# The causal mask of the softmax heads: added by VectorE, or accumulated into the logits by TensorE

## What was changed

VectorE's addition of the mask goes. In its place TensorE makes a third product for each head of a unit, identity times mask matrix over the last 128 columns of the head, accumulated in PSUM onto the two others. It uses all 128 rows of the array. VectorE's maxima then read the finished sums.

```diff
@@ -931,8 +931,6 @@
                     dve.wait_ge(logits[l], u + 1)
                     n = NC // len(heads)
                     s3 = bank(SBANK[u], len(heads), n)
-                    cm = causal[:, :].unsqueeze(1).to_broadcast([P, len(heads), P])
-                    link(V.tensor_tensor(s3[:, :, n - P:n], s3[:, :, n - P:n], cm, ALU.add))
                     c0 = t * NH + heads[0]
                     V.tensor_reduce(nmax[:, c0:c0 + 2 * len(heads) - 1:2], s3, AX, ALU.max, negate=True).then_inc(nmax_ready[l], 1)
 
@@ -1316,7 +1314,9 @@
                         for o, r, hd in both:
                             T.matmul(o, qT[r, hd // 2, t * P:(t + 1) * P], kT[r, hd // 2, 0:n], start=True, stop=False)
                         for o, r, hd in both:
-                            last = T.matmul(o, pick[r, hd, :], negc[r, 0:n], start=False, stop=True)
+                            T.matmul(o, pick[r, hd, :], negc[r, 0:n], start=False, stop=False)
+                        for o, r, hd in both:
+                            last = T.matmul(o[:, n - P:n], ident[:, :], causal[:, :], start=False, stop=True)
                             if i == len(some) - 1:
                                 last.then_inc(logits[l], 1)
```

## The program it belongs to

```python
    def attend_block(args):
        q_blk, c_blk, start = args
        logits = jnp.einsum('bhqd,bkhd->bhqk', q_blk, k, preferred_element_type=jnp.float32) * scale
        logits = logits + c_blk[..., None] - c[:, :, None, :]
        q_pos = start + jnp.arange(Q_BLOCK, dtype=jnp.int32)
        causal = k_pos[None, :] <= q_pos[:, None]
        probs = jax.nn.softmax(jnp.where(causal, logits, -jnp.inf), axis=-1)
        return jnp.einsum('bhqk,bkhd->bqhd', probs.astype(v.dtype), v)
```

## Where the time went without the edit

| | before |
|---|---|
| median of 3 runs | 1723.66 us (1721.26 to 1723.95) |
| span of the profiled execution | 1706.9 us (no own device time is recorded beside it) |
| TensorE matmul (PE) busy | 1582.4 us, 93% |
| TensorE weight load (PEld) busy | 1336.9 us, 78% |
| VectorE (DVE) busy | 1289.7 us, 76% |
| ScalarE (ACT) busy | 1018.1 us, 60% |
| mean granted TensorE clock | 0.960 of full speed |
| chain that ended last, by engine | PE 85%, DVE 10%, ACT 3%, issue 1% |

### Profiler output for the unedited kernel

How to read it: one execution, slowest core, us unless ns; L and a number is a source line. 1 busy time by engine, 2 the same in 40 slices (tenths; PEclk the granted TensorE clock), 3 DMA queues, 4 the chain that set the end, 5 groups by cost and what they waited for, 6 DMA issues and landing times.

```text
span 1706.9 us, 21438 instructions
## 1 busy us (share of the span) xinstructions
PE 1582.4 (93%) x8127; PEld 1336.9 (78%) x8127; DVE 1289.7 (76%) x1084; ACT 1018.1 (60%) x853; POOL 14.5 (1%) x35
## 2 busy tenths in 40 slices
PE   5997799998799778999999999999999999999975
PEld 5986688886698667888888888888888888888864
DVE  5976444445597656898888988889889888988863
ACT  4546243434354625667767777677776767677642
POOL 3000000000000000000000000000000000000000
PEclk9998899999899888999999999999999999999987
DMA  8430355554344035999999999999999999999930
GB/s 249 149 125 24 109 195 193 178 180 138 101 149 137 24 105 201 369 378 328 373 370 327 377 339 359 374 342 357 374 345 356 374 339 358 377 335 365 374 133 25
DMA packets 203166, 439.70 MB, mean 258 GB/s; under 512 B 12072, under 2 KB 31088, under 8 KB 203120
## 3 DMA queue, kind: packets, MB, share of 16 engines
q1 hardware_dynamic: 197040, 437.32, 72.6%
q10 hardware_dynamic: 6080, 1.74, 0.5%
HBM read 437.98 MB, written 1.05 MB: 257 GB/s over the span
## 4 chain that ended last, share of the span: by engine, by line
PE 85%; DVE 10%; ACT 3%; issue 1%; ACTq 0%; POOL 0%; DVEq 0%; POOLq 0%
PE bank L1192 25%; PE bank L1194 25%; PE bank L1193 25%; PE bank L1469 2%; DVE wlo L753 2%; PE bank L1500 1%; PE bank L1187 1%; PE bank L1265 1%; DVE uTl L803 1%; ACT work L502 1%; PE bank L1482 1%; PE bank L1483 1%; ACT work L579 0%; DVE work L798 0%; PE bank L1328 0%
## 5 line engine op out<-in xcount | busy, mean ns | idle before, releaser
L753 DVE TENSOR_TENSOR wlo<-raw,whi 128x2048 fp32r<-128x2048 f32 x415 | 935.0, 2287 | 129.4 <-ACT whi L672 92.8
L672 ACT ACTIVATE whi<-raw 128x2048 fp32r<-128x2048 f32 x341 | 633.0, 1910 | 20.2 <-DMA raw<-in_w_exp_down_dram 11.3
L1192 PE MATMUL bank<-whi,uTh 128*128 128x512 f32 (+1 forms) x1312 | 518.6, 395 | 18.0 <-DVE uTl L803 17.0
L1194 PE MATMUL bank<-whi,uTl 128*128 128x512 f32 (+1 forms) x1312 | 511.2, 390 | 0.0
L1193 PE MATMUL bank<-wlo,uTh 128*128 128x512 f32 (+1 forms) x1312 | 510.9, 389 | 0.0
L1192 PEld LDWEIGHTS bank<-whi,uTh 128*128 128x128 f32 x1312 | 248.8, 190 | 69.2 <-DVE uTl L803 14.6
L1194 PEld LDWEIGHTS bank<-whi,uTl 128*128 128x128 f32 x1312 | 248.6, 189 | 52.0
L1193 PEld LDWEIGHTS bank<-wlo,uTh 128*128 128x128 f32 x1312 | 249.1, 190 | 49.0
L1192 PE MATMUL bank<-whi,hTr 128*128 128x512 f32 x552 | 217.3, 394 | 7.0 <-DVE hTr L979 4.4
L1193 PE MATMUL bank<-wlo,hTr 128*128 128x512 f32 x552 | 216.5, 392 | 0.0
L1194 PE MATMUL bank<-whi,hTr 128*128 128x512 f32 x552 | 216.2, 392 | 0.0
(11 more groups left out here) (215 smaller groups left out, 1135.7 us busy)
## 6 DMA issues: line engine op xcount, KB each, us to landing
raw<-in_w_exp_gate_dram SPq DMA_DIRECT2D x112, 1024.0 KB, 5.2
raw<-in_w_exp_up_dram SPq DMA_DIRECT2D x112, 1024.0 KB, 5.2
raw<-in_w_exp_down_dram SPq DMA_DIRECT2D x112, 1024.0 KB, 5.0
raw<-in_w_in_dram SPq DMA_DIRECT2D x28, 1024.0 KB, 5.4
raw<-in_w_ffn_gate_dram SPq DMA_DIRECT2D x11, 1024.0 KB, 5.2
raw<-in_w_ffn_up_dram SPq DMA_DIRECT2D x11, 1024.0 KB, 5.1
raw<-in_w_ffn_down_dram SPq DMA_DIRECT2D x11, 1024.0 KB, 4.9
raw<-in_w_out_dram SPq DMA_DIRECT2D x8, 1024.0 KB, 5.0
```

Source lines behind the costliest of these rows:

```text
L672: nc.scalar.activation(whi[:, s % SPLIT, :], raw[:, s % RAW, :], ACT.Copy).then_inc(hi_a, 1)
L753: return V.tensor_tensor(wlo[:, n % RAW, :], raw[:, n % RAW, :], whi[:, n % SPLIT, :].bitcast(F32), ALU.subtract).then_inc(lo_ready, 1)
L1192: T.matmul(o, sth, mvh, start=start, stop=False)
L1194: return T.matmul(o, stl, mvh, start=False, stop=stop)
```

## Measured

The edit cost 0.78% of the run time.

The changed kernel takes 1733.93 us (median of 6 runs, 1730.54 to 1736.84), the kernel before 1723.29 us in the runs beside it. The ratio on record is 1.0078 with a 95% interval of 1.0052 to 1.0104: slower by about 13 us (9 to 18 us), where 8 us had been forecast. The quotient of these two medians alone is less, 1.0062 or 10.6 us. The profiled execution took 1735.98 us, its span is 1734.2 us.

The account below looks back on a forecast made before the run. TensorE was taken to set the pace where the change acts. Products of 7.0 to 7.7 us and up to 1.6 us of switches, with nothing saved on VectorE, were summed to 8 us: 1731.6 us, between 1728 and 1736.

Parts of the forecast that it names:

- The removed additions on VectorE lie beside the path and save nothing: Mask additions in both layers, together about 6.2 us, lie beside TensorE's chain; taking them away shortens nothing that ends last.
- 32 mask products cost 7.0 to 7.7 us: 16 added full-array products a layer on TensorE's chain, unable to share the array, at 0.22 to 0.24 us each.
- A bubble of about 0.1 us for each of sixteen switches between half-array and full-array work, at most 1.6 us: On TensorE, eight mask pairs a layer: each of sixteen switches may add about 0.1 us, up to 1.6 us.
- The recurrent products, also on all rows, price a full-array product at up to 0.24 us: Recurrent heads' products on TensorE: 1.93 us for 16 instructions, read as 0.24 us for a product of two.
- Whatever stands behind ScalarE's copy moves with it: Everything behind waits on ScalarE's second copy of the recurrent heads' outputs, so the whole 8 us shifts it.
- No loss if ScalarE set the stage's length: Rival: ScalarE's exponentials and copies set the stage, hiding the added products; about 1720 us, given little chance.

## Afterwards

### Why the prediction was wrong in size and right in mechanism

The main cause of the loss is TensorE. In each layer the stretch from the first logit product to ScalarE's copy of the recurrent heads' outputs grew from 11.05 to 17.39 us, 12.7 us over both layers. The times say about 13 us (ratio 1.0078, 1.0052 to 1.0104, that is 9 to 18 us), where 8 us had been forecast; the median of 1733.93 us still lies in the 1728 to 1736 us that were given. When the kernel before was profiled a second time, it differed from the changed kernel in these two stretches by 12.7 us and in its whole span by 12.5 us: in this pair of executions everything else cancels. And the changed kernel's six times less 12.7 us are 1717.8 to 1724.1 us, with a median of 1721.2 us, within the 1708.89 to 1724.23 us of 26 runs of the kernel before, whose median is 1720.48 us.

- *The removed additions on VectorE lie beside the path and save nothing.* Right. With the addition taken away and no mask product put in, the stretch stayed at 11.05 us and the ratio of the times was 0.9994 (0.9968 to 1.0021). VectorE's idle time before its next reduction grew from 4.23 us to 6.49 us there, and to 6.50 us in the changed kernel.

- *32 mask products cost 7.0 to 7.7 us.* Right. With the mask products grouped in three blocks a layer, a block of eight took 1.98 us and one of four 1.09 us: four products more cost 0.89 us, 0.22 us each, and 32 of them make 7.1 us.

- *A bubble of about 0.1 us for each of sixteen switches between half-array and full-array work, at most 1.6 us.* This step failed, in count and in size; no row of the trace had given the 0.1 us. The array is switched twice for a pair of mask products, from halves to all rows and back, and each switch costs 0.20 us: the mask pair took 0.64 us where its two products need 0.44, and the query-key products behind it took 0.42 us where they need 0.22. Eight pairs make 15 switches a layer, because full-array recurrent products follow the last pair, where the kernel before has one; so 28 more in all, 28 x 0.20 = 5.6 us. With the 7.1 us of products this makes the 12.7 us measured. Two runs show that the switch is the cause and not the product: with the same amount of mask work done in the halves of the array the stretch was 14.62 us, the products' cost alone (11.04 + 8 x 0.45 = 14.64 us); and with the 16 full-array products in three blocks instead of eight it was 15.41 us, shorter by five excursions (to all rows and back) of 0.40 us.

- *The recurrent products, also on all rows, price a full-array product at up to 0.24 us.* The row behind this already held the price of a switch, and it was misread. Those 16 instructions took 1.93 us directly behind half-array work, and 1.73 us in the changed kernel, where they follow the mask on all rows. The difference of 0.20 us is one switch; it was taken for a dearer product. The trace of the kernel before had the clue by itself: further on, the same kind of product took 0.22 us, and eight of those are 1.78 us, not 1.93 us.

- *Whatever stands behind ScalarE's copy moves with it.* Right in the pair of executions just named: the five stretches behind the logits compared there are equal to within 0.2 us each. Between other executions they differ by the clock, which the forecast left out.

- *No loss if ScalarE set the stage's length.* This was given little, rightly: ScalarE waited 6.55 us for TensorE before its first copy in the changed kernel, where it had waited 2.45 us.

The switch's cost bears on a rule of the Trainium skill. "TensorEngine Tiling (Array Packing)", section Key Properties, says that changing the tiling mode drains the engine. The trace agrees in that each change between half-array and full-array products cost 0.20 us, and that products in the two halves follow each other without a gap, 0.22 us a pair; it shows the time, not what the array does in it.

The first profiles of the two kernels differ by 27.3 us in span, and this was no measure of the change. Of the 14.6 us beside the 12.7, 13.7 us lie in stretches with the same TensorE work at another granted clock, and these differed as much between two executions of one kernel: the span of the kernel before was 1706.9 us in one and 1721.7 us in the other. Nor does taking VectorE's addition away bring the longer stretches: the kernel before has them with the addition in place. Why a given execution takes one pattern or the other was not settled, nor why the kernel with half-array mask products took 1721.37 us where its stretches let expect about 1728 us; it may take the quicker pattern more often, which no run shows.

### What to carry to other kernels

Where products on halves of the array run side by side, a full-array product put between them costs its own time and two switches, here 0.40 us an excursion beside 0.22 us a product. Either give the new product the row split of its neighbours or collect the full-array products in few blocks: the stretch was 14.62 us and 15.41 us in these two forms, against 17.39 us. The first of them carried only half of the mask, so a complete mask made in halves was not run. And neither form beat the kernel before, with 11.05 us, because VectorE's addition lay off the path and its removal gave nothing back. To price such a move beforehand, compare a group of rows that follows another kind of product with the same kind further on: the surplus of the first is an estimate of the switch, here 1.93 - 1.78 = 0.15 us from the trace before, where 0.20 us was measured.

And before a difference of two profiles is split among causes, look whether a second profile of the same kernel repeats the stretches that the change doesn't touch.

### What the runs showed of the hardware

A switch between half-array and full-array f32 products cost 0.20 us at the full granted clock, in either direction. At a switch the weight load starts together with its product (both at 129.54 us for the first mask product of the changed kernel, both at 130.18 us for the query-key product behind that pair). With the mask in halves it starts 0.11 us ahead (129.51 and 129.62 us). What else the 0.20 us goes into is not shown.

Beyond that, executions of one kernel spread by up to 15 us (1708.89 to 1724.23 us over 26 runs of the kernel before). The clock behind the logits, where TensorE waits for ScalarE between short bursts, changes between its two levels of 1.2 and 2.4 GHz at different moments. The last products of the softmax heads, 16 instructions of line 1339 in layer 0 of the kernel before, show it. First the first profile, then the second, rows of the timeline:

```profile
152.08 1.99 PE L1339 MATMUL bank<-work 128*128 128x64 f32 x16
```

```profile
152.75 3.52 PE L1339 MATMUL bank<-work 128*128 128x64 f32 x16
```

The granted clock was 1.00 of full speed (2.4 GHz) over the first row and 0.50 (1.2 GHz) over the second. The stretch that holds them took 20.14 us in the first and 22.05 us in the second, at a mean granted clock of 0.75 in both: 1.53 of the 1.91 us between them lie in these two rows. So the length went with which products fell into the low part, not with the mean.
